# Sample attention of a hybrid decoder step: order of the last four projection blocks, held weights, and a key gather in runs of eight tokens

### What does this kernel compute?

```python
def layer(x, ...):
    xn = rmsnorm(x, norm_gain)
    h = jnp.einsum('btd,dn->btn', xn, w_in)
    cb, cc, cu, cz, q, k, v, az, iq, ik, iw, gc, ga = split_cols(h)
    ...
    y_attn = attend(q, k, v, iq, iw, ik) * jax.nn.silu(az)
    m = (jax.nn.sigmoid(gc) * jnp.einsum('btc,cd->btd', y_conv, w_up_conv)
         + jax.nn.sigmoid(ga) * jnp.einsum('bta,ad->btd', y_attn, w_up_attn))

def sample_attention(q, k_new, v_new, qi, wi, kidx_new, cache_k, cache_v, cache_kidx, page_table):
    kidx_past = cache_kidx[page_table].reshape(DB, past, IDX_DIM)
    ...
    sel = indexer_select(qi, wi, kidx_all, q_pos, min(TOPK_MAX, L // 4))
    phys = jax.vmap(lambda pt, ii: pt[ii])(page_table, ps // PAGE_SIZE)
    kg = jnp.where(in_past, cache_k[phys, off], gather_rows(k_new, ns))
    vg = jnp.where(in_past, cache_v[phys, off], gather_rows(v_new, ns))
    return sparse_attend(q, kg, vg, sel, q_pos)
```

### What does the change do?

The last four of the ten blocks are no longer done one after another with all five chunks: first all four do chunks 2 to 4 (tokens 848 and later), then all four do chunks 0 and 1. Their weights stay in memory all the while, in the two slots, in `relu`, and in `qs` with a new tile. The place for the keys of pair 2 lies now over the last 1024 columns of each of the eight rows of `xnT`, and is asked for once only the eight steps of chunks 0 and 1 are left; the values of pair 1 lie over the first 1024 columns and are asked for at the end, as before. Since these places are pieces of 8 tokens (4 KB) in each partition row, a gather into them is eight indirect DMAs of 4 KB rows instead of two of 16 KB rows. The order of the queue is otherwise kept.

```diff
+        runs = m.sb("runs", [P, 4, DB], I32)
...
+        w_last = [c.qs[:].rearrange("p a n t -> p (a n t)").rearrange("p (k n) -> p k n", n=P),
+                  m.sb("w_last", [P, KC // 2, P])]
...
-        xnT = c.xnT[:].rearrange("p k t -> p (k t)")
-        held = [x.rearrange("p (u v d) -> p u v d", u=2, v=TPR) for x in (
-            big[:, 2 * KEYS:], xnT[:, 0:2 * TPR * P], xnT[:, 2 * TPR * P:4 * TPR * P])]
+        held = [x.rearrange("p (u k) (j d) -> p u k j d", u=2, d=P) for x in (
+            big[:, 2 * KEYS:].rearrange("p (k n) -> p k n", k=KC), c.xnT[:, :, S + ST - D:], c.xnT[:, :, 0:D])]
...
-        steps = [(j, ch) for j in range(len(loads)) for ch in range(NCH)]
+        whole = len(loads) - 4
+        steps = [(j, ch) for j in range(whole) for ch in range(NCH)]
+        for part in (range(2, NCH), range(2)):
+            steps += [(j, ch) for j in range(whole, len(loads)) for ch in part]
+        FREED = len(steps) - 4 * 2
...
+        w_of = [c.w_rest[:, (slot0 + j) % 2] for j in range(whole + 2)]
+        w_of += [relu[:].rearrange("p s (k n) -> p (s k) n", n=P)]
+        def weights(j, k):
+            return w_of[j][:, k, :] if j < whole + 3 else w_last[k // 4][:, k % 4, :]
...
-                    if ch == NCH - 1 and j + 2 < len(loads):
+                    if ch == NCH - 1 and j < whole:
                         load(j + 2)
+                    if i == RESTS[1] - 1:
+                        load(whole + 2)
+                        load(whole + 3)
...
+                        for k in range(4 if to else 0):
+                            pool.indirect_dma_start(held[to][:, u, k].rearrange("p j d -> p (j d)"), None,
+                                                    src.rearrange("l n (q t) h d -> (l n q) (t h d)", q=4 * QT),
+                                                    bass.IndirectOffsetOnAxis(
+                                                        ap=runs[:, k, 2 * p + u:2 * p + u + 1], axis=0)).then_inc(done, 16)
...
+                pool.wait_ge(rest_done, FREED)
+                keys(2)
                 pool.wait_ge(rest_done, len(steps))
-                keys(2)
                 values(1)
```

More of the change, by code:

```diff
@@ L918, in stage_sample_attention @@
         big = m.sb("big", [P, 2 * KEYS + 2 * TPR * P])
-        w_rest, rest, hits = c.w_rest, c.rest, c.hits[0:ST]
+        rest, hits = c.rest, c.hits[0:ST]
+        w_last = [c.qs[:].rearrange("p a n t -> p (a n t)").rearrange("p (k n) -> p k n", n=P),
+                  m.sb("w_last", [P, KC // 2, P])]
         masks = c.work.rearrange("p (a n) -> p a n", a=2)
@@ L922, in stage_sample_attention @@
         relu = m.sb("relu", [P, 2, 512])
-        att = m.sb("att", [P, 2, HD])
+        att = [c.iksT, m.sb("att", [P, HD])]
         found = m.sb("found", [P, 3, PAIRS])
@@ L956, in stage_sample_attention @@
         w_loaded = [m.sem(f"w_loaded{s}") for s in range(2)]
-        first_in = m.sem("first_in")
+        ranged = m.sem("ranged")
+        first_in, w_kept = m.sem("first_in"), m.sem("w_kept")
         rest_stored = [m.sem(f"rest_stored{s}") for s in range(2)]
@@ L970, in stage_sample_attention @@
         slot0 = AttentionPlan().loads_in_all
+        w_of = [c.w_rest[:, (slot0 + j) % 2] for j in range(whole + 2)]
+        w_of += [relu[:].rearrange("p s (k n) -> p (s k) n", n=P)]
+        def weights(j, k):
+            return w_of[j][:, k, :] if j < whole + 3 else w_last[k // 4][:, k % 4, :]
         K_HELD, V_HELD = (0, 0, 1, 0), (0, 2, 1, 2)
+        PARTS = (32, 128, 128)
         with m.round() as block:
@@ L979, in load @@
                     g, n = loads[j]
-                    sp.dma_start(w_rest[:, (slot0 + j) % 2], win[:, :, GROUPS[g] + n * P:GROUPS[g] + (n + 1) * P]
-                                 ).then_inc(w_loaded[j % 2], 16)
+                    if j == whole + 2:
+                        sp.wait_ge(i_summed, len(items))
+                    cols = slice(GROUPS[g] + n * P, GROUPS[g] + (n + 1) * P)
+                    if j < whole + 3:
+                        sp.dma_start(w_of[j], win[:, :, cols]).then_inc(w_loaded[j % 2] if j < whole + 2 else w_kept, 16)
+                        return
+                    for half in range(2):
+                        sp.dma_start(w_last[half][:], win[:, 4 * half:4 * half + 4, cols]).then_inc(w_kept, 16)
                 for q in range(QT):
@@ L990, in _ @@
                                  ).then_inc(rest_stored[i % 2], 16)
-                    if ch == NCH - 1 and j + 2 < len(loads):
+                    if ch == NCH - 1 and j < whole:
                         load(j + 2)
+                    if i == RESTS[1] - 1:
+                        load(whole + 2)
+                        load(whole + 3)
                 for s in range(2):
                     sp.wait_ge(rest_stored[s], 16 * ((len(steps) + 1 - s) // 2))
+                sp.wait_ge(w_kept, 48)
                 sp.wait_ge(biased, 1)
@@ L1028, in _, with gather @@
                                         pattern=[[DT, DB], [0, DT]], channel_multiplier=-1).then_inc(masked, 1)
-                def gather(dst, src, p, done):
+                def gather(to, src, p, done):
                     for u in range(2):
[L1032 to L1035, removed]
+                        if to == 0:
+                            pool.indirect_dma_start(held[0][:, u].rearrange("p k j d -> p (k j d)"), None,
+                                                    src.rearrange("l n (q t) h d -> (l n q) (t h d)", q=QT),
+                                                    bass.IndirectOffsetOnAxis(ap=rows[:, 2 * p + u:2 * p + u + 1], axis=0)
+                                                    ).then_inc(done, 16)
+                        for k in range(4 if to else 0):
[3 more added lines that the diff above has]
+                                                        ap=runs[:, k, 2 * p + u:2 * p + u + 1], axis=0)).then_inc(done, 16)
                 def keys(p):
-                    gather(held[K_HELD[p]], a["cache_k"], p, k_in[p])
+                    gather(K_HELD[p], a["cache_k"], p, k_in[p])
                 def values(p):
-                    gather(held[V_HELD[p]], a["cache_v"], p, v_in[p])
+                    gather(V_HELD[p], a["cache_v"], p, v_in[p])
                 def replicate(p):
@@ L1055, in _ @@
                 values(0)
+                pool.wait_ge(ranged, 1)
                 pool.wait_ge(biased, 1)
@@ L1075, in _ @@
                 for p in range(PAIRS):
-                    pool.wait_ge(k_in[p], 32)
-                    pool.wait_ge(v_in[p], 32)
+                    pool.wait_ge(k_in[p], PARTS[K_HELD[p]])
+                    pool.wait_ge(v_in[p], PARTS[V_HELD[p]])
                 for n in range(2):
@@ L1087, in project_rest @@
                         t0, width = CHUNKS[ch]
-                        if ch == 0 and j >= 2:
+                        if 2 <= j < whole + 2 and ch in (0, 2):
                             pe.wait_ge(w_loaded[j % 2], 16 * (j // 2))
+                        if j >= whole + 2:
+                            pe.wait_ge(w_kept, 48)
                         if i >= 2:
@@ L1094, in project_rest @@
                         for k in range(KC):
-                            ins = nc.tensor.matmul(ps_r[:, i % 2, 0:width], w_rest[:, (slot0 + j) % 2, k, :],
+                            ins = nc.tensor.matmul(ps_r[:, i % 2, 0:width], weights(j, k),
                                                    c.xnT[:, k, t0:t0 + width], start=(k == 0), stop=(k == KC - 1))
@@ L1147, in turn_keys @@
                         if ch == 0 and u == 0:
-                            pe.wait_ge(k_in[p], 32)
+                            pe.wait_ge(k_in[p], PARTS[K_HELD[p]])
                         if g >= 2:
@@ L1151, in turn_keys @@
                         for n in range(4):
-                            ins = nc.tensor.transpose(ps_t[:, g % 2, n, :], held[K_HELD[p]][:, u, ch * 4 + n, :], c.ident[:])
+                            ins = nc.tensor.transpose(ps_t[:, g % 2, n, :], held[K_HELD[p]][:, u, ch // 2, ch % 2 * 4 + n, :], c.ident[:])
                         ins.then_inc(k_turned, 1)
@@ L1194, in weigh @@
                     if q == 0:
-                        pe.wait_ge(v_in[p], 32)
+                        pe.wait_ge(v_in[p], PARTS[V_HELD[p]])
                         if p >= 2:
@@ L1203, in weigh @@
                                 ins = nc.tensor.matmul(ps_i[half, p % 2, 0:P], probT[:, e % 2, n, half],
-                                                       held[V_HELD[p]][:, u, v, :], start=(v == 0), stop=False)
+                                                       held[V_HELD[p]][:, u, v // 8, v % 8, :], start=(v == 0), stop=False)
                             else:
@@ L1218, in turn_att @@
                     pe.wait_ge(normalised, p + 1)
-                    nc.tensor.transpose(ps_i[0:HD, p % 2, P:2 * P], att[:, p % 2, :], c.ident[:]).then_inc(att_turned, 1)
```

(6 more changed lines are left out.)

### What did one profiled run look like?

How to read it: one execution, slowest core, us unless ns; L and a number is a source line. 1 busy time by engine, 2 the same in 40 slices (tenths; PEclk the granted TensorE clock), 3 DMA queues, 4 the chain that set the end, 5 groups by cost and what they waited for, 6 DMA issues and landing times. The chain is left out here.

```text
span 2836.4 us, 31368 instructions
## 1 busy us (share of the span) xinstructions
PE 2640.2 (93%) x11706; PEld 1462.7 (52%) x11706; DVE 1928.7 (68%) x3926; ACT 831.6 (29%) x1363; POOL 48.4 (2%) x65
## 2 busy tenths in 40 slices
PE   7987999899999999999999998799999868999988
PEld 5743444454544545454545454554555546676653
DVE  4309899996797989897989998218995014454442
ACT  4222223322323233323333423412121433221210
POOL 0000000000000000000000000010000100000000
PEclk9998999999999999999999999899999989999999
DMA  7111111111111111110101011042324849453307
GB/s 212 35 37 34 45 42 39 35 44 38 41 42 31 41 35 36 31 44 29 44 26 44 23 40 34 5 164 83 105 98 126 228 185 306 157 183 104 130 30 31
DMA packets 212168, 215.33 MB, mean 76 GB/s; under 512 B 76208, under 2 KB 198704, under 8 KB 208368
## 3 DMA queue, kind: packets, MB, share of 16 engines
q1 hardware_dynamic: 203824, 153.13, 18.9%
q0 software_dynamic: 7072, 60.18, 6.8%
q10 hardware_dynamic: 1120, 0.00, 0.1%
HBM read 157.56 MB, written 55.72 MB: 75 GB/s over the span
## 5 line engine op out<-in xcount | busy, mean ns | idle before, releaser
L787 PE MATMUL attn_ps_r<-xnT,early 128*128 128x424 f32 (+2 forms) x2464 | 993.4, 543 | 30.5 <-ACT early L638 15.7
L115 DVE TENSOR_SCALAR_CACHE_REDUCE early<-early 128x384 uint8<-128x384 f32 (+13 forms) x462 | 681.8, 1476 | 11.5
L787 PEld LDWEIGHTS attn_ps_r<-xnT,early 128*128 128x128 f32 x2464 | 443.1, 191 | 441.9 <-issue 424.3
L1095 PE MATMUL samp_ps_r<-xnT,early 128*128 128x424 f32 (+1 forms) x800 | 286.8, 521 | 6.2 <-PEq L89 6.2
L657 ACT ACTIVATE attn_probT<-attn_ps_p 128x512 f32<-128x512 f32 (+1 forms) x288 | 151.8, 571 | 405.4 <-PE attn_ps_p L832 405.3
L1662 PE MATMUL merge_ps_y<-merge_w_out,merge_merged 128*128 128x512 f32 (+1 forms) x544 | 235.0, 592 | 1.2 <-DVE merge_merged L1791 1.2
L1095 PEld LDWEIGHTS samp_ps_r<-xnT,early 128*128 128x128 f32 x800 | 152.5, 191 | 138.2 <-issue 137.6
L715 DVE SCALAR_TENSOR_TENSOR early<-attn_relu,early 128x512 f32<-128x512 f32 (+3 forms) x266 | 182.1, 685 | 30.9 <-ACT attn_relu L674 3.4
L638 ACT ACTIVATE early<-attn_ps_r 128x424 f32<-128x424 f32 (+1 forms) x130 | 67.9, 523 | 427.2 <-PE attn_ps_r L787 425.9
L817 PE MATMUL attn_ps_s<-kT,qT 64*128 64x512 f32 (+3 forms) x640 | 162.9, 588 | 26.0 <-DVE early L744 19.0
L832 PE MATMUL attn_ps_p<-ident,prob 128*128 128x128 f32 x1088 | 155.7, 282 | 25.5 <-ACT prob L693 25.4
(11 more groups left out here) (236 smaller groups left out, 2309.7 us busy)
## 6 DMA issues: line engine op xcount, KB each, us to landing
rest_t<-early SPq DMA_DIRECT2D x144, 212.0 KB, 1.9
early<-in_w_in SPq DMA_DIRECT2D x104, 256.0 KB, 3.4
early<-in_x_prompt SPq DMA_DIRECT2D x16, 512.0 KB, 3.9
merge_x<-in_x_prompt SPq DMA_DIRECT2D x8, 1024.0 KB, 5.0
out_y_prompt<-merge_y POOLq DMA_DIRECT2D x16, 512.0 KB, 5.0
rest_t<-early SPq DMA_DIRECT2D x36, 208.0 KB, 2.1
merge_ga<-rest_t SPq DMA_DIRECT2D x7, 1024.0 KB, 10.8
merge_gc<-rest_t SPq DMA_DIRECT2D x7, 1024.0 KB, 9.5
```

What stands on the lines that cost most here:

```text
L115: self.v.done(self.nc.vector.tensor_scalar(self.hits, self.x, limit, None, op, ALU.add, accum_out=self.count))
L787: ins = nc.tensor.matmul(ps_r[:, 0:width], w_rest[:, n % 2, k, :], c.xnT[:, k, t0:t0 + width], start=(k == 0), stop=(k == KC - 1))
L1095: ins = nc.tensor.matmul(ps_r[:, i % 2, 0:width], w_rest[:, (slot0 + j) % 2, k, :], c.xnT[:, k, t0:t0 + width], start=(k == 0), stop=(k == ...
```

### What were the times without the change?

| | us |
|---|---|
| median of three runs | 2839.86 |
| profiled execution, its own time | 2838.16 |
| profiled execution, span | 2836.4 |
| TensorE busy, whole span | 2640.2 (93%) |
| DMA issues of the sample stage: keys into `big` after the projections, issue to landing | 55.0 |
| mean granted clock, share of full speed | 0.977 |

### What was expected?

It took transfers ahead of the keys of pair 3 to bound TensorE after its last projection: 2839.9 - 14 (gather) + 1.5 (small pieces) = 2827 us, rounded down for the clock to 2826 us, range 2818 to 2835 us.

### Did it help?

Run time stayed within half a per cent, down by 0.35%.

| | before | after |
|---|---|---|
| median of six runs, us | 2838.84 (2836.08 to 2840.79) | 2828.64 (2827.74 to 2830.30) |
| profiled execution, its own time, us | 2838.16 | 2827.74 |
| profiled execution, span, us | 2836.4 | 2826.0 |

The ratio is 0.9965, with a 95% interval of 0.9954 to 0.9977: 10.2 us faster. The forecast was 2826 us, within 2818 to 2835 us.

What follows compares the result with a forecast made beforehand.

Steps and rivals of the forecast that it cites:

- What bounds: After the last projection: bytes ahead of the keys of pair 3 count; losing the 6.3 us wait saves nothing by itself.
- The size of the gain: Full stretch of transfers: 4.2 MB fewer at 301 GB/s land the keys of pair 3 14 us earlier, near 2268 us.
- The cost of small pieces: Values of pair 1 in the full stretch: 4 KB rows in eight issues lose 1 to 2 us.
- The window: Last eight projection steps: 64 matmuls take 22.9 us, enough for the early gather of pair 2's keys, needing 14 us.
- The wait that is left: TensorE, ready at 2256 us, still waits some 12 us for the keys of pair 3, landing near 2268 us.
- a better clock: TensorE's clock, 0.63 of full speed in the long wait, falls less with shorter waits: 2827 rounded down to 2826 us.
- The other side: 4 KB rows halve three gathers' rate; the early gather delays the last steps' stores some 5 us: 2845 us; slower, chance 0.05.

### Why was the prediction nearly right, and where it was too large?

**Main cause.** The kernel became 10.2 us faster (2838.8 to 2828.6 us) because the gather of the keys of pair 2, 4.2 MB, left the full stretch of transfers that ends with the keys of pair 3, and went into a stretch where the DMA engines had room (busy 0.69 of the time before, 0.97 with the gather in it). The keys of pair 3, for which TensorE waits, landed 62.4 instead of 72.3 us after the end of the projections. With that one gather put back behind the projections, and everything else of the change kept, the kernel took 2839.2 us.

**What bounds: right.** The prediction said that what counts is how many bytes lie ahead of the keys of pair 3, and that the 6.3 us wait for the keys of pair 2 saves nothing by itself. With the gather put back that wait was 15.3 us and the next one 12.8 us, against 6.3 and 19.4 us before: 9 us more in the first, 6.6 us less in the second, and the time was the same. With nothing but the small pieces put into the kernel before, the waits were 15.0 and 11.0 us, and the time again the same. And leaving out the values of pair 1, which TensorE never waits for, brought the landing 11.0 us forward and took 12.9 us off.

**The size of the gain: the step that failed.** The prediction put the price of the gather at 4.2 MB / 301 GB/s = 14 us, the mean rate of the first 30 us of the full stretch. It measured 9.9 us (before against after), 10.8 us (with the gather put back) and, for the other gather in that stretch, 11.0 us. So 4.1 us of the forecast gain were not there. The mean rate mixes gathers with loads of another queue and with the replicas of the bias (the mask, written to memory once and read back for each of the eight heads), and the replicas are slower per byte. Where gathers run alone, the stretches show it (kernel before, then kernel after; the last number is GB/s):

```profile
2290.00:2298.00 8.00, 8.00 (x50) 4.20 (x48) 0.00 (x0) 6.52 (x13) 0.00 (x0) 1.00 1.01 426
```
```profile
2270.00:2282.00 12.00, 11.88 (x66) 7.41 (x68) 0.00 (x0) 8.49 (x16) 0.00 (x0) 0.86 1.03 408
```

At 426 GB/s 4.2 MB are 9.9 us. While mostly replicas run (1.4 of 1.7 MB), the engines are just as full and move half of that (kernel before):

```profile
2250.00:2258.00 8.00, 7.84 (x96) 6.04 (x92) 0.00 (x0) 2.39 (x4) 0.00 (x0) 1.00 1.00 207
```

The replicas of pairs 2 and 3, 4.3 MB in all, held the keys of pair 3 back by 23.0 us: so much earlier these landed when the replicas were left out. The stretches at 426 and at 207 GB/s stood in the trace of the kernel before. By the Trainium skill, page "DMA: Bandwidth & Descriptors", section "Bandwidth", a load of 16 MB reaches 425 GB/s; the 426 GB/s of the trace agree.

That the forecast still lay within 3 us of the measured time is in part luck: it counted from the median of the first three runs (2839.9 us), 1 us above that of all six, and it took off 1.5 us for small pieces that no run shows.

**The cost of small pieces: not seen.** 1 to 2 us were taken for gathers in eight issues of 4 KB rows. With nothing but these pieces put into the kernel before, it took 2839.4 against 2838.8 us, with an interval of 0.1% (3 us) to either side, too wide to exclude 1 to 2 us. But the keys of pair 3 landed only 0.2 us later after the end of the projections, though two gathers in pieces lay ahead of them.

**The window: misread, without harm.** The prediction took the last eight steps (a step is one block of the projection by one chunk of tokens) as 64 matmul records and 22.9 us. But each matmul leaves two records. A step has eight matmuls; in the changed kernel the weights of the last one lie half in `qs` and half in `w_last`, four matmuls and eight records each:

```profile
2202.04 3.01 PE L1132 MATMUL samp_ps_r<-xnT,qs 128*128 128x424 f32 x8
2204.88 3.01 PE L1132 MATMUL samp_ps_r<-xnT,samp_w_last 128*128 128x424 f32 x8
```

That is 5.7 us for a step and some 45 us for eight, and the gather left 44.6 us ahead of the next one. It took at most 34.9 us from its first issue to its last landing, beside the replicas of pairs 0 and 1. With only 22.9 us it would by that not have been over when the projections ended, and part of its bytes would have stayed in the full stretch.

**The wait that is left: too short.** Some 12 us were forecast for the keys of pair 3, 18.3 us were measured. Of the difference, 4.1 us are the gather that was worth 9.9 and not 14 us. Most of the rest is that TensorE came 8.9 us sooner to that point, counted from the end of the projections, and not only the 6.3 us of the lost wait: the wait had also brought half clock behind it. The first 16 transposes for pair 2, in the kernel before and then after:

```profile
2229.49 3.77 PE L1152 MATMUL samp_ps_t<-ident,xnT 128*128 128x128 f32 x16 [6.28 <-DMA xnT<-in_cache_k,samp_rows]
```
```profile
2221.33 1.09 PE L1189 MATMUL samp_ps_t<-ident,xnT 128*128 128x128 f32 x8
2222.68 1.14 PE L1189 MATMUL samp_ps_t<-ident,xnT 128*128 128x128 f32 x8 [0.25 <-ACT samp_keysT L1309]
```

The granted clock was 0.50 from 2230 to 2232 us before (1.2 GHz, the lower of its two levels), behind 6.3 us without matmuls, and 1.00 from 2212 to 2251 us after. The time was not on the path, since TensorE only waited longer afterwards. The 1 us that was taken for a better clock did not come either: the long wait stayed almost as long, and behind it the first 16 transposes took 3.61 us, against 3.77 us before.

**The other side.** Neither of its parts happened: gathers in 4 KB rows did not go at half the rate (408 against 426 GB/s), and the early one held up no projection, since TensorE was busy for all of the 34 us from 2163 to 2197 us, in which nearly all of it ran.

### What carries over to other kernels?

Where an engine waits for the last of a row of transfers, look for what can be taken out of the row and put where the DMA engines have room, and price it by the rate that this kind of transfer has when it runs alone in the trace, not by the mean of the stretch. A wait for an earlier transfer of the row is worth nothing by itself: shorten or lengthen it, and the last one gives it back. The cheapest bytes were moved here; about as many bytes of replicas take twice as long (23.0 us), and the kernel without them was 16.5 us faster than the changed one, with TensorE waiting for ScalarE and no longer for the keys of pair 3.

### What did the runs show of the hardware?

A DMA share of 1.00 says that the engines are full, not that they move much: it stands beside 207 GB/s (mostly replicas of a bias, each row read eight times from memory) and beside 426 GB/s (gathers of 16 KB rows). Packets of nearly the same size show it too: in these two stretches of the kernel before, one of a replica (16,640 bytes) took 1.2 us at the median, one of a gather (16,384 bytes) 0.6 us. Whether the repeated reading makes the difference was not tested.

The length of a gather's rows changed little in how fast it went alone (408 against 426 GB/s), and more in how it shared with another queue. Two loads of 1 MB each that SyncE asked for next to the gathers landed in 30.9 us (median) beside 16 KB rows, and in 17.9 us beside 4 KB rows; in turn TensorE waited 15.0 us for the keys of pair 2 instead of 6.3 us. The rows are of the kernel before, and of the kernel before with pieces:

```profile
early<-in_w_up_attn SPq DMA_DIRECT2D x2, 1024.0 KB, 30.9
early<-rest_t SPq DMA_DIRECT2D x1, 512.0 KB, 77.5
```
```profile
early<-in_w_up_attn SPq DMA_DIRECT2D x2, 1024.0 KB, 17.9
early<-rest_t SPq DMA_DIRECT2D x1, 512.0 KB, 32.1
```

The Trainium skill, page "DMA: Bandwidth & Descriptors", section "Queues, rings and completion order", has each DMA engine take turns between its queues, a packet at a time. The rows fit that: with shorter rows in one queue the other would get its turn sooner. But the pieces also reach the queue in eight issues over 9 us instead of two within 2 us, and no run tells the two apart. It changed nothing in the end here, as the sum of bytes ahead of the last gather was the same.
